# Tokens of the routed experts gathered once, into 512 packed places

**Profile.** The page is one execution under the profiler, slowest core; times in us unless marked ns, Lnnn a source line. Parts: engine busy times, 40 slices in busy tenths (PEclk is TensorE's granted clock), DMA queues, the critical chain, the costliest instruction groups (busy, mean ns, idle before and its releaser), DMA issues.

```text
span 1627.9 us, 23954 instructions
## 1 busy us (share of the span) xinstructions
PE 1565.2 (96%) x9663; PEld 1220.4 (75%) x9663; DVE 1033.9 (64%) x1603; ACT 650.7 (40%) x927; POOL 0.2 (0%) x4
## 2 busy tenths in 40 slices
PE   6999899999999998999999999999999999999998
PEld 3788656766787875567667868977647788989998
DVE  3667744423795377544237969449857664699886
ACT  3445332322573343223225763424234442354443
POOL 0000000000000000000000000000000000000000
PEclk9999999999999999999999999999999999999999
DMA  9977798888998597987888973325713333645540
GB/s 351 307 232 244 281 347 332 321 336 326 364 339 289 183 352 280 359 335 300 343 323 363 343 256 104 109 79 202 250 60 91 104 117 125 211 154 183 182 156 27
DMA packets 188245, 393.12 MB, mean 241 GB/s; under 512 B 11365, under 2 KB 102232, under 8 KB 174824
## 3 DMA queue, kind: packets, MB, share of 16 engines
q1 hardware_dynamic: 186462, 390.21, 66.9%
q10 hardware_dynamic: 1674, 1.38, 0.3%
HBM read 390.52 MB, written 1.05 MB: 241 GB/s over the span
## 4 chain that ended last, share of the span: by engine, by line
PE 82%; DMA 7%; DVE 6%; ACT 3%; issue 1%; ACTq 0%; SPq 0%; DVEq 0%
PE bank L718 10%; PE bank L1143 8%; PE bank L1705 8%; PE bank L1170 4%; PE bank L1206 4%; PE bank L1448 4%; PE bank L745 4%; PE bank L1156 4%; PE bank L1716 4%; DMA ring<-in_moe_w_up_dram 3%; PE bank L1239 3%; PE bank L762 3%; PE bank L1224 2%; PE bank L923 2%; PE bank L864 2%; PE bank L778 2%
## 5 line engine op out<-in xcount | busy, mean ns | idle before, releaser
L2717 DVE TENSOR_TENSOR parts<-ring,parts 128x2048 fp32r<-128x2048 f32 x84 | 191.7, 2291 | 169.5 <-ACT parts L2015 169.0
L1803 ACT ACTIVATE work<-bank 128x256 f32<-128x256 f32 (+3 forms) x228 | 99.4, 448 | 366.8 <-PE bank L718 58.1
L2015 ACT ACTIVATE parts<-ring 128x2048 fp32r<-128x2048 f32 x84 | 160.4, 1920 | 154.1 <-DMA ring<-in_moe_w_up_dram 49.5
L718 PE MATMUL bank<-hh,ring 128*128 128x256 f32 x640 | 141.5, 380 | 2.3 <-ACT work L1803 1.8
L718 PEld LDWEIGHTS bank<-hh,ring 128*128 128x128 f32 x640 | 120.6, 190 | 21.4 <-issue 5.8
L1143 PE MATMUL bank<-parts 128*128 128x512 f32 x576 | 132.5, 391 | 0.0
L1705 PE MATMUL bank<-parts 128*128 128x256 f32 x1056 | 128.6, 284 | 2.2 <-DVE parts L3346 2.2
L1705 PEld LDWEIGHTS bank<-parts 128*128 128x128 f32 x1056 | 127.6, 192 | 3.0 <-issue 3.0
L1143 PEld LDWEIGHTS bank<-parts 128*128 128x128 f32 x576 | 107.7, 188 | 27.2 <-issue 4.9
L1170 PE MATMUL bank<-ring,work 128*64 128x512 f32 x512 | 113.4, 595 | 5.6 <-DMA ring<-in_moe_w_up_dram 5.6
L3301 DVE TENSOR_TENSOR parts<-ring,parts 128x2048 fp32r<-128x2048 f32 x37 | 84.8, 2292 | 14.2 <-ACT parts L2328 13.6
(11 more groups left out here) (386 smaller groups left out, 2672.9 us busy)
## 6 DMA issues: line engine op xcount, KB each, us to landing
ring<-in_moe_w_gate_dram SPq DMA_DIRECT2D x64, 1024.0 KB, 9.4
ring<-in_moe_w_up_dram SPq DMA_DIRECT2D x64, 1024.0 KB, 6.0
ring<-in_moe_w_down_dram SPq DMA_DIRECT2D x64, 1024.0 KB, 9.1
ring<-in_ada_w_dram SPq DMA_DIRECT2D x48, 1024.0 KB, 8.7
ring<-in_w_in_dram SPq DMA_DIRECT2D x32, 1024.0 KB, 5.9
ring<-in_w_mod_dram SPq DMA_DIRECT2D x24, 1024.0 KB, 7.3
ring<-in_w_up_dram SPq DMA_DIRECT2D x22, 1024.0 KB, 5.1
ring<-in_gla_w_in_dram SPq DMA_DIRECT2D x12, 1024.0 KB, 8.8
```

The costliest lines, as they stand in the source:

```text
L718: ins = pe.matmul(ps[:, 0:n], w[:, k, m * P:(m + 1) * P], rhs(k), start=k == 0, stop=k == kt - 1)
L1803: act.activation(dst, view, func, **kw).then_inc(tiles.taken, 1)
L2015: act.activation(moe_w[:, i % 3, 0, :], ring[:, g % RING, :], ACT.Identity)\
L2717: dve.tensor_tensor(moe_w[:, i % 3, 1, :], ring[:, (MOE_AT[layer] + AT[n, kind, half, 0]) % RING, :], moe_w[:, i % 3, 0, :].bitcast(F32), ...
```

**Starting point.**

| what | us |
|---|---|
| median of 3 runs | 1632.86 (1630.31 to 1633.09) |
| the profiled execution's own time | 1629.92 |
| span of the profile | 1627.9 |
| TensorE matmul busy | 1565.2 (96%) |
| VectorE busy | 1033.9 (64%) |
| ScalarE busy | 650.7 (40%) |

**Reference program.**

```python
def grouped_moe(h, router_w, router_bias, w_gate, w_up, w_down):
    scores = jax.nn.sigmoid((t @ router_w).astype(jnp.float32))
    sel = scores + router_bias.astype(jnp.float32)
    ...
    _, local = lax.top_k(in_group, TOP_K)
    expert_idx = grp[:, None] * EXPERTS_PER_GROUP + local
    w = jnp.take_along_axis(scores, expert_idx, axis=1)
    w = w / jnp.sum(w, axis=-1, keepdims=True)
    combine = jnp.sum(jax.nn.one_hot(expert_idx, N_EXPERTS, dtype=jnp.float32) * w[..., None], axis=1)
    out = jnp.zeros_like(t)
    for e in range(N_EXPERTS):
        he = jax.nn.silu(t @ w_gate[e]) * (t @ w_up[e])
        out = out + combine[:, e:e + 1] * (he @ w_down[e])
    return out.reshape(B, S, D)
```

**Modification.** All experts' tokens are packed into 512 places without gaps, in order of rank, so one gather does for pairs, tiles and the last expert. The starts of the experts in the packed places are read into registers of ScalarE and VectorE, and slices at these addresses are copied for each unit. The combine weights of the places are formed in the packed order and turned by TensorE. VectorE takes the first place of each expert straight from the comparisons, and forms the ranks and the order behind the picks and the low rows. The running numbers of the places are formed once at the start and not in each layer.

```diff
 # VectorE, the router's tables
-                v(dve.tensor_reduce(r_place, r_gt, AX, add))
-                tt(r_of, r_place..., steps..., ALU.is_equal)
-                tt(r_ofe, r_of, steps..., mul)
-                v(dve.tensor_reduce(r_mine, r_ofe, AX, add))
-                v(dve.tensor_copy(order[:, :], r_mine), sem("order_ready"))
-                bases = con[:, C_BASE:C_BASE + EXPERTS].unsqueeze(2).to_broadcast(table)
-                tt(r_ofe, r_of, bases, mul)
-                v(dve.tensor_reduce(r_base, r_ofe.rearrange("p r e -> p e r"), AX, add))
+                tt(r_ofe, r_gt, r_n.unsqueeze(1).to_broadcast(table), mul)
+                v(dve.tensor_reduce(r_base, r_ofe, AX, add))
...
-                picks(PAIRED, PLACES)
+                picks()
                 rows_low(1)
                 rows_low(2)
                 rows_low(3)
+                v(dve.tensor_reduce(r_place, r_gt, AX, add))
+                tt(r_of, r_place..., steps..., ALU.is_equal)
+                tt(r_ofe, r_of, steps..., mul)
+                v(dve.tensor_reduce(r_mine, r_ofe, AX, add))
+                v(dve.tensor_copy(order[:, :], r_mine), sem("order_ready"))
+                for i, of_expert in enumerate((r_base, r_n)):
+                    tt(r_ofe, r_of, of_expert.unsqueeze(1).to_broadcast(table), mul)
+                    v(dve.tensor_reduce(r_ranked[:, i, :], r_ofe, AX, add))
+                    if i == 0:
+                        v(dve.memset(x_placed[:, :, PLACES:], 0.0))
+                        v(dve.tensor_copy(starts[:, :], r_ranked[:, 0, :]), sem("starts_ready"))
...
-                picks(0, PAIRED)
...
-                for j in range(KT):
-                    ps = take()
-                    took(dve.tensor_copy(x_tile[:, j, :], ps))
 # VectorE, the combine weights of the places
+                took(dve.tensor_copy(placed_own[:, 0:PLACES], ps[0:EXPERTS, :]))
...
+                for i in range(4):
+                    v(dve.tensor_copy(unit_own[:, i, :], placed_own[:, placed(3 + i, P)]))
+                    for r in range(2):
+                        v(dve.tensor_copy(unit_own[:, 4 + i, 64 * r:64 * r + 64], placed_own[:, placed(7 + 2 * i + r, 64)]))
...
 # ScalarE
+                def placed(rank, n):
+                    if rank not in at_register:
+                        at_register[rank] = act.value_load(starts[0:1, rank:rank + 1], min_val=0, max_val=PLACES)
+                    return bass.ds(at_register[rank], n)
+                def x_paired(i):
+                    if i >= 2:
+                        act.wait_ge(*used(2 * i - 4, "up", 1))
+                    for r in range(2):
+                        act.activation(x_pair[:, i % 2, :, 64 * r:64 * r + 64], x_placed[:, :, placed(7 + 2 * i + r, 64)],
+                                       ACT.Identity).then_inc(sem("x_paired"), 1)
+                act.wait_ge(sem("starts_ready"), layer + 1)
...
                 for j in range(KT):
-                    take(x_pair[:, j, :], n=512)
+                    take(x_placed[:, j, 0:PLACES], n=PLACES, done=j == KT - 1 or None)
+                x_paired(0)
 # TensorE
                 def pair_in(n, kind):
+                    pe.wait_ge(sem("x_paired"), 9 * layer + 2 * UNITS[n][1] + 2)
...
-                                ins = pe.matmul(unit_bank(n, kind, 0)[64 * r:64 * r + 64, :], x_pair[:, k, at:at + 64],
+                                ins = pe.matmul(unit_bank(n, kind, 0)[64 * r:64 * r + 64, :],
+                                                x_pair[:, UNITS[n][1] % 2, k, 64 * r:64 * r + 64],
...
                 def places():
-                    for tile in range(8):
-                        for t in range(TT):
-                            pe.matmul(ps[:, 32 * tile:32 * tile + 32], pick[:, t, tile * P:(tile + 1) * P],
...
                     for t in range(TT):
+                        for o in range(2):
+                            ins = pe.matmul(ps[0:EXPERTS, :], r_own_parts[:, t, o, :], pick[:, t, :],
...
+                def owns_turned():
+                    pe.wait_ge(sem("unit_own"), layer + 1)
+                    ps = to_dve.fill(pe)
+                    for u in range(9):
+                        ins = pe.transpose(ps[:, EXPERTS * u:EXPERTS * u + EXPERTS], unit_own[:, u, :],
...
-                            for j in range(4):
-                                gather(to_dve, j, 0)
+                            owns_turned()
                         turn(n)
...
-                            for j in range(4, KT):
-                                gather(to_dve, j, 0)
```

More of the change, by code:

```diff
@@ L38 @@
 FEW = 32
[L39 to L42, removed]
+PLACES = 4 * P
 UNITS = (("pair", 0), ("full", 0), ("pair", 1), ("full", 1), ("pair", 2), ("full", 2), ("pair", 3),
@@ L128 @@
 SLOT = 2048
-C_ID, C_ONE, C_SGN, C_EPS, C_IOTA, C_TRI, C_RANGE, C_BACK, C_BASE, C_SLOT, C_BLK, C_ROT, C_COS, C_SIN, C_FWD, C_BWD, C_SEL, C_TALLY, C_END = np.cumsum(
-    [0, 128, 128, 1, 1, 4, 16, 16, 16, 16, 9, 128, 128, 256, 256, 128, 128, 192, 16]).tolist()
+C_ID, C_ONE, C_SGN, C_EPS, C_IOTA, C_TRI, C_RANGE, C_BACK, C_SLOT, C_BLK, C_ROT, C_COS, C_SIN, C_FWD, C_BWD, C_SEL, C_TALLY, C_END = np.cumsum(
+    [0, 128, 128, 1, 1, 4, 16, 16, 16, 9, 128, 128, 256, 256, 128, 128, 192, 16]).tolist()
 def constants():
@@ L162, in constants @@
     c[:, C_BACK:C_BACK + EXPERTS] = EXPERTS - 1 - np.arange(EXPERTS)
-    c[:, C_SLOT:C_SLOT + 8] = 1 + s[:, None] + P * np.arange(8)[None, :]
-    c[:, C_SLOT + 8] = 1 + FEW_AT + s % FEW
-    c[:, C_BASE:C_BASE + EXPERTS] = BASES
+    c[:, C_SLOT:C_SLOT + 4] = s[:, None]
+    c[:, C_SLOT + 4:C_SLOT + 8] = (s % 64)[:, None]
+    c[:, C_SLOT + 8] = s % FEW
     for q in range(4):
@@ L381, in build @@
         order = ctx.enter_context(nc.sbuf_tensor("order", [P, EXPERTS], mybir.dt.int32))
+        starts = ctx.enter_context(nc.sbuf_tensor("starts", [P, EXPERTS], mybir.dt.int32))
         pick = ctx.enter_context(nc.sbuf_tensor("pick", [P, TT, PLACES], F32R))
+        numbers = sb("numbers", [P, PLACES])
         put = ctx.enter_context(nc.sbuf_tensor("put", [P, 2, T], F32R))
@@ L475, in build @@
         again(MOE_PARTS)
-        x_pair = room(KT, PAIRED)
-        r_from = used[0]
-        x_tile = room(KT, 4 * P)
+        x_placed, x_pair = room(KT, PLACES + P), room(2, KT, P)
         r_scale, r_own = room(9), room(32)
-        moe_end = used[0]
-        again(r_from)
-        numbers = room(PLACES)
         r_s, r_sel, r_pair, r_gs, r_gm, r_key, r_km, r_oh = (room(32), room(32), room(8, 6), room(8), room(2), room(8),
@@ L487, in build @@
         r_place, r_mine, r_base, r_at = room(16), room(16), room(16), room(32)
-        r_slot, r_sum, r_by, r_combr = room(2, TT), room(2), room(2, 16, 16), room(32)
+        r_slot, r_sum, r_combr = room(2, TT), room(2), room(32)
+        r_by = lnt.rearrange("p (t r e) -> p t r e", t=TT, r=EXPERTS)
         r_own_parts = room(TT, 2, EXPERTS, of=work_rounded)
-        assert used[0] <= r_from + KT * 4 * P
-        again(moe_end)
+        r_ranked, r_unit = room(2, EXPERTS), room(2, 9)
+        r_valid, r_at_place = room(9), room(9)
+        inv_words = inv.rearrange("p b t -> p (b t)")
+        placed_own = inv_words[0:EXPERTS, 0:PLACES + P]
+        unit_own = inv_words[0:EXPERTS, PLACES + P:PLACES + 10 * P].rearrange("p (u n) -> p u n", u=9)
         he_of = lambda b: hh[:, 4 + 2 * b:6 + 2 * b, T:TC]
@@ L1089, in experts, with gather @@
                 marks["mod_turned", copies] = to_dve.n
-                def gather(to, j, at):
+                def gather(to, j):
                     ps = to.fill(pe)
@@ L1095, in gather @@
                         for t in range(TT):
-                            ins = pe.matmul(ps[:, :], token_rows[:, o, t, j, :], pick[:, t, at:at + 512],
+                            ins = pe.matmul(ps[:, :], token_rows[:, o, t, j, :], pick[:, t, :],
                                             start=(o, t) == (0, 0), stop=(o, t) == (1, TT - 1))
@@ L1100, in experts @@
                 pe.wait_ge(sem("rows_high"), 4 * layer + 4)
-                first_in = to_act.n
                 opened = [to_act.fill(pe, j) for j in range(4)]
@@ L1105, in experts @@
                         if o == 0:
-                            pe.wait_ge(sem("picked"), 4 * layer + t + 1)
+                            pe.wait_ge(sem("picked"), 2 * layer + t + 1)
                         else:
@@ L1109, in experts @@
                         for j, ps in enumerate(opened):
-                            ins = pe.matmul(ps[:, :], token_rows[:, o, t, j, :], pick[:, t, PAIRED:PAIRED + 512],
+                            ins = pe.matmul(ps[:, :], token_rows[:, o, t, j, :], pick[:, t, :],
                                             start=(o, t) == (0, 0), stop=(o, t) == (1, TT - 1))
@@ L1114, in experts @@
                 for j in range(4, KT):
-                    gather(to_act, j, PAIRED)
-                bank_zero = max(j for j in range(KT) if act_turns[first_in + j] == 0)
```

(108 more changed lines are left out.)

**After the run.** The kernel now needs 0.91% more time.

The changed kernel took 1645.09 us (median, 1643.12 to 1649.8) against 1631.59 us before in the same comparison: a ratio of 1.0091, 95% interval 1.0072 to 1.0111. It is slower by 13.5 us.

A forecast was written before the change was run, and what follows sets the result against it. Transfers were taken to bound the kernel from the start of the routed experts. Down weights 5.5 us later in each layer made 11 us over two layers, with gather removal paying nothing: 1643.5 us, range 1634 to 1651.

The forecast's parts named there:

- the order of the weights: Start of the routed experts: written 7 us later, so down weights land 5.5 us later; 11 us in two layers.
- the copies of the slices: On ScalarE and VectorE in the routed experts: said to cost little where these engines have slack; no size given.
- the removed second gather: TensorE, 3.97 and 3.90 us in a layer: nearly all under the transfers, so removing it pays nothing there.
- The rival: Queue catches up the late start in the slots; removed gathers count, some 6 us a layer: 1621 us; faster given 0.13.

**Why the total came out near the forecast, and which step of it failed.**

The main cause of the slowdown is that VectorE reads 13 addresses into registers, one ahead of each slice copy, in the middle of the chain from the placement products to the first down product. In the first layer that loop took 12.6 us (225.1 to 237.7), TensorE idled 6.42 us for it, and its granted clock fell to 0.50; the down product behind it took 10.01 us where 7.3 were needed before. With the loads alone moved into an idle time of VectorE the kernel took 1637.7 us instead of 1645.1: 7.4 of the 13.5 us. In its own comparison it was still 6.8 us slower than before.

- Forecast: the order of the weights, written 7 us late, makes the down weights land 5.5 us later and costs 11 us in two layers. The delay of the order was right, 7.0 us. The term was mis-sized, and in the changed kernel it was not what bound: counted from the counting of the tokens, the down weights landed 2.3 to 3.3 us later in the first layer, and TensorE came to them later still. In the kernel before, with only the order moved, the late order cost 8.0 us, and in the first layer by another path: the gate products started 2.5 us later and took 9.59 us instead of 7.09 at a lower clock, while the down product waited for no transfer. In the changed kernel, issuing the weights 4.8 us earlier by that alone won nothing (1645.3 against 1645.1 us), because TensorE waited for VectorE longer than for the weights. Only with the loads out of the way did an early order win 3.2 us (1637.7 to 1634.5).
- Forecast: the copies of the slices cost VectorE little, where it has slack. This is the step that failed. The copies do cost little, about 0.2 us each; each of them, though, stood behind a register load and came 0.94 us after the one before. The slack was there before, 5.1 us of idle VectorE from 218.8 to 223.9 us, but the loop needed 12.6, and the change itself made the chain run through it: placement products, copies, turned weights, scales, hidden product, down product.
- Forecast: the removed second gather, 7.9 us of TensorE in a layer, pays nothing, since it lay under transfers. The runs agree, though none took the gather away by itself. With the order and the loads both moved, the second half of the down product still waited 2.55 us for its transfer, and the kernel took 1634.5 us, 1.0021 (1.0004 to 1.0039) of the time before, though both halves of that gather were gone. The rival, that the queue catches up and the gathers count, gave 1621 us and was not seen in any run.
- Not foreseen: TensorE's clock. Before, with the second gather, TensorE was busy for 3.77 of 5 us from 235 to 240 us, and its granted clock was 1.00. After, it was busy for 1.14 of 5 us there, and the clock stood at 0.50, that is 1.2 of 2.4 GHz. The 32 matmuls of the down product then took 10.01 us, where before two times 16 took 3.65 each: 2.7 us lost in the first layer. The Trainium skill, in "TensorE: Matmul & The Clock Gate", Part 1, says that the throttled state is the default and that activity releases it; the trace agrees, with 0.50 granted after the idle stretch and 1.00 again from 250 to 255 us.
- Not foreseen: one gather for all means that the first pair must wait until all eight banks are evicted and its two slices copied. ScalarE also loaded two starts into registers ahead of the first eviction, 1.3 us (204.10 to 205.42). In every changed kernel the trace shows 1.98 us of TensorE's waiting for the slices ahead of the gate products; before, they started with no wait behind the gather. With order and loads moved, 3.6 us over the time before remain in two layers; in the first the gate products start 3.3 us later after the count than before and take 8.78 us instead of 7.09, and the transfer engines are used at 0.62 in that time, while the queue waits for slots. The late start of the gate is the likely holder of that; no run took it away, so it is not shown. With the whole ranking ahead of the picks as well, the gate products took 7.09 us again and the evictions waited no more, but the picks came later: the gate started 21.4 us after the count, where it was 17.8 before, and the kernel took 1633.7 us against 1629.2 before.

So it was luck that the forecast time of 1643.5 us came near 1645.1: the sum had a late order of 11 us in the place of register loads that it put at little. The parts overlap and do not add. The late order, 7 us, was worth 8.0 us alone in the kernel before; 4.8 us of it, undone, were worth nothing in the changed kernel as it stood and 3.2 us once the loads were moved.

Summed over both layers, the stretch from the counting of the tokens to the full unit is 16.7 us longer after; 11.1 with the loads moved and 5.3 with the order moved too. What each profile lost or gave back behind the first count but outside these stretches ranged from -3.9 to +1.1 us, and its cause stays open.

**What to carry to other kernels.**

A slice at a register address has two prices, the copy and the load of the register, and the second does not show as busy time: put all the loads at a place where the engine is idle, as early as the addresses are known. When work is taken from TensorE under a transfer, look at what else changes there: a chain on another engine that now has nothing to run under, and the clock, which here stood at 1.00 with the work and at 0.50 without it. And try every suspected cost with the others removed too: the late order looked free until the loads were out of its way.

**What the runs showed of the hardware that was not expected.**

- One register load on VectorE is a load of 0.30 us (303 ns median, 553 the longest), register arithmetic of 0.19 us, and gaps; the copy behind it starts only then. With the loads ahead of the loop, three copies took 0.97 us together. The Trainium skill, in "DMA: Bandwidth & Descriptors", section "Latency and other measured facts", gives a `tensor_load` a floor of about 600 ns. All 26 loads here, which the trace calls TENSOR_LOAD, lay below that, so the measurement decides.
- Transfers issued 7.2 us later, in the kernel before, cost 4.0 us in a layer. In the first layer the gate started only 2.5 us later, and the down product's wait of 1.23 us for its weights was gone; but the gate took 2.5 us longer, at a lower clock, after TensorE had idled 4.98 us.
